# Hybrid diffusion block on 8 cores: rotation tables ahead of the modulation's columns, the C stack stored in one transfer per tile, third buffers, states 8 slots behind, and the GLU's inputs loaded in parts

## The chip, the cores and the metric

The kernel runs on all 8 cores of one Trainium2 chip. Each core computes one latent request of 1024 tokens and four context requests of 256 tokens, with the same weights. The cores don't exchange data. The metric is the device time of the slowest core in microseconds.

## The reference, cut to what matters

```python
def trunk_layer(x, mod, h0_f, h0_b, p):
    shift_m, scale_m, gate_m, shift_f, scale_f, gate_f = jnp.split(mod, N_MOD, axis=-1)
    h = rmsnorm(x, p["g_pre_mix"]) * (1.0 + scale_m) + shift_m
    proj = h @ p["w_in"]                                     # 2048 -> u_a, v_a, u_b, 1024 each
    u_a, v_a, u_b = jnp.split(proj, [D_CHUNK, 2 * D_CHUNK], axis=-1)
    y_a = chunk_mlp_mixer(u_a, v_a, p["chunk_w_s"], p["chunk_b_s"], p["chunk_g_v"])
    y_b, hf, hb = s5_mixer(u_b, ...)                         # 64 groups, both directions, then a GLU
    mix = jnp.concatenate([rmsnorm(y_a, p["g_out_a"]), rmsnorm(y_b, p["g_out_b"])], axis=-1) @ p["w_out"]
    x = x + gate_m * rmsnorm(mix, p["g_post_mix"])
    h = rmsnorm(x, p["g_pre_ffn"]) * (1.0 + scale_f) + shift_f
    f = jnp.square(jax.nn.relu(h @ p["w_ff1"])) @ p["w_ff2"]
    x = x + gate_f * rmsnorm(f, p["g_post_ffn"])
    return x, hf, hb

# mod = silu(c) @ w_ada + b_ada (2048 -> 6 * 2048), for the latent's c and for c_ctx
# chunk mixer:  z = w_s[h] @ rmsnorm(v)[chunk of 128] + b_s;  y_a = u * z
# s5_mixer:     h[t] = lam_bar * h[t-1] + b_bar * u[t]  (complex, forward and backward);
#               y = gelu(Re(C_f h_f + C_b h_b) + d * u);  y_b = y * sigmoid(y @ w_glu + b_glu)
```

## The kernel before, in words

Every engine runs a program written out by hand, in order, and waits on semaphores. SyncE (SP) issues the transfers of activations and constants, GpSimd (POOL) those of the weights, which it also converts to bf16. A barrier of all five engines stands between the stages.

**Start.** The modulation's first 32 pieces of `w_ada` (512 KB each) come through a ring of 4 buffers; TensorE multiplies them as they land (`mods`). Meanwhile VectorE and GpSimd build the B stack tile by tile (`gen_b`, tiles gt = 0 to 7), TensorE flips it (`flip_b`, semaphore `bt`), and VectorE adds the position embedding to the eight latent tiles `XS` (`pos`). Then come four things:
- 16 **tables** (c = 0 to 15) of sines and cosines of the state's rotation. For each, VectorE makes four passes over 516 columns (the product `tt` and the three of `turns`), ScalarE a `Sin` twice into `TAB[c % 2]`, and SP stores it to `rec1_d` (516 KB).
- Four **turns** q = 0 to 3: half of one sequence's tokens each, normalised and transposed on TensorE by a product with `DIAG`, which VectorE makes from the mean square (`start_rms`), and evicted by ScalarE with the modulation's scale and shift (`turned`). Turns 0 and 1 are of the latent tiles. For 2 and 3 SP loads the context's tiles (`xload`, 4 each) into the same `XS`, and ScalarE squares them (`squares`).
- The **C stack**, eight tiles of `CSB[gt % 2]`: VectorE makes a part with `gen_c`, GpSimd another, ScalarE a negated copy (`act_cs`). SP stores each tile to `rec2_d`. Tile gt waits until the store of tile gt - 2 has landed (`cs_free`).
- Eight **strips**, which TensorE makes from C and B (`strips(gt)`, all in PSUM bank 4), VectorE copies to `STRP` (`dve_strip`), and SP stores to `kst_d`.

**Main loop**, slots t = 0 to 75. Slots 0 to 31 make v (16 matmuls of 512 columns), slots 32 to 63 make U and Z of the chunk mixer. From slot `LAG` = 12 on there are also the states s = t - LAG: `states`, VectorE's `step` (rotation, scan, rotation back), and every second slot `out` and `gelu`, whose result SP stores to `y_d` (`store_y`). `ub_of(t)` puts the four matmul groups of each u_b tile 8 slots ahead of its first state. Each of slots 0 to 63 also takes a piece of `w_ada` for the rest of the modulation. A small planner (`wanted`, `free_at`) gives each piece its ring buffer and the slot from which GpSimd may issue it. The barrier of the start lies at slot `LAG`, so slots 0 to 11 run before it. Per head h of the chunk mixer SP loads `WSTF` and `BROW` (`head_load`), and VectorE makes `WSTR` from them (`wst`, L1262).

**GLU.** SP loads all of y (`YG`, eight transfers of 1 MB), ScalarE and VectorE cast it, TensorE multiplies with `w_glu` in 32 tiles i; the sum of squares of half u = 0 is taken at tile 17 (`glu_total`), and its ratio is spread over the later tiles (`glu_quot`, `glu_ratio_act`, `glu_rat`, `glu_mt`).

**Back.** 16 token tiles i: `project(i)` (four blocks nb of 16 matmuls with `w_out`), eviction to `MIX`, norm, gate (`GM`, loaded from `rows_d`), residual, second norm, and `flip`. `w_out`'s blocks 2 and 3 and `GM` go where the halves of `YG` lay, so they wait for the last `glu_mt` of that half. Then the feed-forward layer: 32 groups of ff1 and ff2 (L1718, L1743), TensorE all through.

## Time and profile before

| | us |
|---|---|
| median of 3 runs (range) | 3265.3 (3260.7 to 3643.4) |
| the profiled execution: its own time | 3259.4 |
| its span, slowest core (core 4) | 3257.8 |
| the other cores' spans | 3229.7 to 3257.2 |
| TensorE busy | 2750.6 (84%) |
| VectorE, ScalarE, GpSimd busy | 1765.0, 713.6, 708.8 |

| stage of core 4 | from | to |
|---|---|---|
| start, up to the last turn | 0 | 336 |
| slots 0 to 11 | 336 | 444 |
| slots 12 to 31 (v) | 444 | 599 |
| slots 32 to 63 (U, Z) | 599 | 895 |
| slots 64 to 75 (states alone) | 895 | 963 |
| GLU | 967 | 1078 |
| projection and norms | 1078 | 1380 |
| feed-forward | 1380 | 3258 |

Times within a trace count from the start of the span. In a line of the timeline, the bracket at the end is the idle time of that engine before the instruction, and what ended it. Two of the three runs lie within 0.2% of each other; the profiled execution is 6 us under the median.

### The profile page before, as it was taken

To read this page: it belongs to the slowest core of one execution; us is meant where nothing else is said; L and a number is where in the kernel's file an instruction comes from. 1 tells how busy PE (TensorE), PEld (TensorE's weight loads), DVE (VectorE), ACT (ScalarE), POOL (GpSimd) and SP (SyncE) were. 2 spreads that over 40 slices of the span, in tenths; PEclk is the share of its full clock that TensorE was granted. 3 is DMA by queue.
4 is the path that set the end of the run, shared out by engine and by line. 5 is a ranking of instruction groups with operands and counts; after the bars stand their busy time and mean duration, and the time that the engine had idled before them with its cause. 6 is when DMAs were issued, how large, how long until landed. Compare 5 with 4: busy or idle time off the path is not lost.

```text
span 3257.8 us, 44370 instructions; the slowest of 8 cores (3229.7 to 3257.8 us)
## 1 busy us (share of the span) xinstructions
PE 2750.6 (84%) x14899; PEld 1320.4 (41%) x14899; DVE 1765.0 (54%) x2671; ACT 713.6 (22%) x1253; POOL 708.8 (22%) x569
## 2 busy tenths in 40 slices
PE   1444779878846599999999999999789999999994
PEld 1244434434422254444444444444334444444441
DVE  6744435666676666614535454545815454545358
ACT  1246323323315444441010101000120001010100
POOL 3614523354523222200000000000310000000004
PEclk9997889988858899999999999999889999999997
DMA  9978779988736643275556565555686565656554
GB/s 218 208 169 187 123 120 169 167 134 140 142 92 162 123 148 127 114 127 75 78 78 78 78 76 80 71 79 72 155 168 78 73 82 70 81 72 79 78 78 181
DMA packets 364729, 376.92 MB, mean 116 GB/s; under 512 B 78992, under 2 KB 307152, under 8 KB 352480
## 3 DMA queue, kind: packets, MB, share of 16 engines
q0 software_dynamic: 263024, 207.63, 47.7%
q1 hardware_dynamic: 101488, 166.45, 16.1%
q8 instruction: 130, 2.13, 0.3%
q14 instruction: 87, 0.71, 0.1%
HBM read 507.40 MB, written 74.25 MB: 179 GB/s over the span
## 4 chain that ended last, share of the span: by engine, by line
PE 66%; DMA 11%; DVE 9%; issue 5%; POOL 3%; ACT 2%; SPq 2%; DVEq 0%; POOLq 0%; ACTq 0%
PE PS L1718 26%; PE PS L1743 25%; DMA SB<-w_ada 4%; PE PS L1669 4%; PE PS L1016 3%; PE PS L1027 3%; PE PS L1035 1%; DMA SB<-w_ff 1%; PE PS L569 1%; POOL SB L1637 1%; DMA ys<-SB 1%; SPq L378 1%; DMA SB<-brow 1%; DVE SB L1915 1%; DMA SB<-ymix 1%
## 5 line engine op out<-in xcount | busy, mean ns | idle before, releaser
L1743 PE MATMUL PS<-SB 128*128 128x512 bf16 x4096 | 905.1, 383 | 45.9 <-DVE SB L1901 36.4
L1718 PE MATMUL PS<-SB 128*128 128x512 bf16 x4096 | 894.3, 380 | 18.7 <-DMA SB<-w_ff 17.7
L1901 DVE TENSOR_TENSOR SB<-PS,SB 128x512 f32<-128x512 f32 x960 | 654.9, 690 | 144.6 <-DVE SB L1901 100.6
L1743 PEld LDWEIGHTS PS<-SB 128*128 128x128 bf16 x4096 | 402.9, 99 | 543.0 <-issue 70.7
L1718 PEld LDWEIGHTS PS<-SB 128*128 128x128 bf16 x4096 | 401.6, 98 | 506.0 <-issue 26.6
L1889 DVE TENSOR_TENSOR SB<-SB 128x512 bf16<-128x512 f32 x256 | 183.7, 719 | 773.1 <-ACT SB L1830 773.1
L1830 ACT ACTIVATE SB<-PS 128x512 f32<-128x512 f32 x256 | 152.1, 597 | 1471.4 <-PE PS L1718 1471.4
L1557 POOL DMA_DIRECT2D SB<-w_ff x128 | 121.4, 948 | 1608.0 <-PE PS L1718 815.8
L1669 PE MATMUL PS<-SB 128*128 128x512 bf16 x1024 | 229.6, 386 | 14.8 <-ACT SB L1450 6.2
L429 PE MATMUL PS<-SB 128*128 128x2 bf16 x1536 | 53.4, 164 | 152.4 <-DMA SB<-w_ada 152.4
L1669 PEld LDWEIGHTS PS<-SB 128*128 128x128 bf16 x1024 | 101.2, 99 | 138.1 <-issue 24.2
L1016 PE MATMUL PS<-SB 128*128 128x512 bf16 x512 | 135.3, 425 | 23.5 <-SPq L289 17.0
L974 POOL TENSOR_TENSOR SB<-SB 128x512 bf16<-128x512 f32 x64 | 78.0, 1235 | 281.3 <-DVE SB L1251 241.5
L429 PEld LDWEIGHTS PS<-SB 128*128 128x128 bf16 x1536 | 48.2, 100 | 177.1 <-issue 175.0
L1035 PE MATMUL PS<-SB 128*128 128x512 bf16 x512 | 119.2, 387 | 0.0
L1027 PE MATMUL PS<-SB 128*128 128x512 bf16 x512 | 118.4, 385 | 0.0
L1637 POOL TENSOR_TENSOR SB<-SB 128x2048 f32<-128x2048 f32 x16 | 72.1, 4508 | 186.8 <-DVE SB L1856 174.5
L415 POOL DMA_DIRECT2D SB<-w_ada x96 | 74.0, 773 | 128.4 <-PE PS L429 84.1
L1162 ACT ACTIVATE SB<-SB 128x512 f32<-128x512 f32 x64 | 46.1, 722 | 243.0 <-DVE SB L1251 225.9
L1651 POOL TENSOR_TENSOR SB<-SB 128x2048 f32<-128x2048 f32 x16 | 72.2, 4513 | 107.4 <-DVE SB L1926 67.5
L569 PE MATMUL PS<-SB 128*128 128x128 f32 x512 | 71.2, 307 | 27.7 <-DVE SB L861 16.0
L1016 PEld LDWEIGHTS PS<-SB 128*128 128x128 bf16 x512 | 52.3, 107 | 91.9 <-issue 50.2
(189 smaller groups left out, 2415.4 us busy)
## 6 DMA issues: line engine op xcount, KB each, us to landing
SB<-w_ff POOLq DMA_DIRECT2D x128, 1024.0 KB, 11.7
SB<-w_ada POOLq DMA_DIRECT2D x96, 512.0 KB, 13.6
SB<-xp SPq DMA_DIRECT2D x16, 1024.0 KB, 6.2
ys<-SB SPq DMA_DIRECT2D x16, 1024.0 KB, 4.7
yp<-SB SPq DMA_DIRECT2D x16, 1024.0 KB, 3.9
SB<-rec SPq DMA_DIRECT2D x32, 386.0 KB, 4.7
rec<-SB SPq DMA_DIRECT2D x16, 516.0 KB, 3.4
SB<-xs SPq DMA_DIRECT2D x8, 1024.0 KB, 28.1
```

The lines of the kernel that those rows point to most:

```text
L569: mm = e.matmul(PS[b][:, t * 128:(t + 1) * 128], lhsT=XS[(q % 2) * 4 + t][:, k * 128:(k + 1) * 128], rhs=DIAG[t], start=True, stop=True)
L1016: mm = e.matmul(p[:, :], lhsT=wv[:, k, :], rhs=HT[u][:, k, h * 512:(h + 1) * 512], start=(k == 0), stop=(k == 15))
L1027: mm = e.matmul(p[:, :], lhsT=HT[u][:, k, n * 128:(n + 1) * 128], rhs=WV[cb][:, k, :], start=(k == 0), stop=(k == 15))
L1035: mm = e.matmul(p[:, :], lhsT=wv[:, k, :], rhs=HT[u][:, k, hf * 512:(hf + 1) * 512], start=(k == 0), stop=(k == 15))
L1557: C("ffp_%d" % (p % 3), 16).inc(e.dma_start(out=dst, in_=src), p)
L1637: done.inc(e.tensor_tensor(out=XT[i % 2][:, :], in0=XT[i % 2][:, :], in1=MIX[i % 2], op=ALU.add), ("x1", i))
L1669: mm = e.matmul(PS[nb][:, :], lhsT=HTU[u][k][:, t * 128:(t + 1) * 128], rhs=WO[nb][:, k, :], start=(k == 0), stop=(k == 15))
L1718: mm = e.matmul(PS[(G * 8 + i) % 4][:, :], lhsT=wv[:, k, (cc % 2) * 128:(cc % 2 + 1) * 128], rhs=HTU[u][k][:, th * 512:(th + 1) * 512], st ...
L1743: mm = e.matmul(PS[4 + n % 4][:, :], lhsT=AT[G % 2][:, cc, t * 128:(t + 1) * 128], rhs=wv[:, cc, (nb % 2) * 512:(nb % 2 + 1) * 512], start ...
L1830: done.inc(e.activation(out=RT[n % 4], in_=PS[n % 4][:, :], func=AF.Relu), ("relu", G, i))
L1889: done.inc(e.tensor_tensor(out=AT[G % 2][:, cc, th * 512:(th + 1) * 512], in0=R, in1=R, op=ALU.mult), ("sq", G, i))
L1901: done.inc(e.tensor_tensor(out=fsl, in0=PS[4 + n % 4][:, :], in1=fsl, op=ALU.add), ("f", G, n))
```

## The change

Seven edits, all of order, buffers and transfers; the arithmetic is the same.
1. The 16 tables stand ahead of the modulation's scale (`SCM`), of `start_rms(0)` and of all turns, on VectorE and on ScalarE. The context's tiles are loaded after all tables: four after turn 0, four after turn 1 and the first C store.
2. `rec2_d` has rows of 864 columns, so a tile of the C stack is stored whole, by one transfer in place of eight. `strips(0)` to `strips(4)` come among the turns, `strips(5)` to `(7)` in slots 0 to 2; `STRP` has two buffers (the second in `FSR`).
3. `LAG` is 8: 72 slots, states 8 slots behind, the barrier at slot 8. The load of the first half of v's weights (`WV[0]`) moves behind tile 4 of the C stack on GpSimd.
4. `WSTF` and `BROW` have three buffers, and `head_load` runs 4 slots earlier.
5. Six of the eight loads of `YG` are issued in slot 66, the load of `w_glu` in slot 64.
6. In the GLU `glu_total(0)`, `glu_quot`, `glu_ratio_act`, `glu_rat` and `glu_mt` come one or two tiles earlier.
7. In the back stage the projections of tiles 0 and 1 go half by half: (0, nb 0 and 1), (1, nb 0 and 1), (0, nb 2 and 3), (1, nb 2 and 3); `flip(0)` follows. ScalarE makes the second half's `glu_mt` ahead of the evictions (1, 0), (1, 1), (0, 2), (0, 3).

VectorE at the end of the position work, before: the modulation's columns (L805, L806), the mean squares and `DIAG` (L855 to L861), and then the tables' four passes (L701 to L707).

```order
L803 TENSOR_TENSOR SB<-SB 128x1024
L805 COPY SB<-PS 128x64
L806 SCALAR_TENSOR_TENSOR SB<-SB 128x32
L855 TENSOR_TENSOR SB<-SB 128x4
L857 RECIPROCAL SB<-SB 128x4
L861 TENSOR_SCALAR SB<-SB 128x128 x4
L701 TENSOR_TENSOR SB<-SB 128x516
```

The same place of the changed kernel: the first table behind the position work, with its four passes; and then the end of the last table with what follows it.

```order
L808 TENSOR_TENSOR SB<-SB 128x1024
L706 TENSOR_TENSOR SB<-SB 128x516
L710 TENSOR_SCALAR SB<-SB 128x516
L711 SCALAR_TENSOR_TENSOR SB<-SB 128x516
L712 SCALAR_TENSOR_TENSOR SB<-SB 128x516
```

```order
L712 SCALAR_TENSOR_TENSOR SB<-SB 128x516
L820 COPY SB<-PS 128x64
L821 SCALAR_TENSOR_TENSOR SB<-SB 128x32
L858 TENSOR_TENSOR SB<-SB 128x4
L860 RECIPROCAL SB<-SB 128x4
L864 TENSOR_SCALAR SB<-SB 128x128 x4
L829 TENSOR_TENSOR SB<-SB 128x576
```

The copy that waits for the modulation (L805, now L820) moved from ahead of all 16 tables to behind them.

SP at the end of the main loop and the start of the GLU, before (L892 loads a C stack, L925 stores y, L1309 loads YG):

```order
L887 DMA SB<-rec 128x772
L892 DMA SB<-rec 128x768
L925 DMA ymix<-SB 8x16x128 x4
L892 DMA SB<-rec 128x768
L925 DMA ymix<-SB 8x16x128 x4
L892 DMA SB<-rec 128x768
L925 DMA ymix<-SB 8x16x128 x12
L1309 DMA SB<-ymix 128x2x1024 x4
L1312 DMA rows<-SB 64x128
L1314 DMA ns<-SB 128x512
L1309 DMA SB<-ymix 128x2x1024 x4
```

And now:

```order
L890 DMA SB<-rec 128x772
L1317 DMA SB<-ymix 128x2x1024 x6
L895 DMA SB<-rec 128x864
L928 DMA ymix<-SB 8x16x128 x4
L895 DMA SB<-rec 128x864
L928 DMA ymix<-SB 8x16x128 x4
L895 DMA SB<-rec 128x864
L928 DMA ymix<-SB 8x16x128 x12
L1317 DMA SB<-ymix 128x2x1024
L1328 DMA rows<-SB 64x128
L1330 DMA ns<-SB 128x512
L1317 DMA SB<-ymix 128x2x1024
```

Six loads of 1 MB moved ahead of the last three loads of C stacks and the last stores of y; two stay behind the barrier.

ScalarE between the GLU and the back stage, before (L1765 evicts a projection, L1450 is the root of the ratio, L1458 is `glu_mt`):

```order
L1765 ACTIVATE SB<-PS1,SB 128x512
L1450 ACTIVATE SB<-SB 128x512 x2
L1765 ACTIVATE SB<-PS2,SB 128x512
L1765 ACTIVATE SB<-PS3,SB 128x512
L1535 ACTIVATE SB<-SB 128x1
L1458 ACTIVATE SB<-SB 128x8x8x16 x8
L1765 ACTIVATE SB<-PS0,SB 128x512
```

And now:

```order
L1782 ACTIVATE SB<-PS1,SB 128x512
L1465 ACTIVATE SB<-SB 128x512 x2
L1473 ACTIVATE SB<-SB 128x8x8x16 x8
L1782 ACTIVATE SB<-PS0,SB 128x512
L1782 ACTIVATE SB<-PS1,SB 128x512
L1782 ACTIVATE SB<-PS2,SB 128x512
L1782 ACTIVATE SB<-PS3,SB 128x512
L1550 ACTIVATE SB<-SB 128x1
```

The eight `glu_mt` moved from behind the evictions of blocks 2 and 3 to ahead of them.

The diff, cut to its core:

```diff
-    rec2_d = scratch("rec2", [32, 128, 768], BF16)
+    rec2_d = scratch("rec2", [32, 128, 864], BF16)
...
-    WSTF = [carve(A_W, 128) for _ in range(2)]
-    BROW = [carve(A_W, 128) for _ in range(2)]
+    WSTF = [carve(A_W, 128) for _ in range(3)]
+    BROW = [carve(A_W, 128) for _ in range(3)]
-    REC2 = [carve(A_WORK, 384).bitcast(BF16) for _ in range(3)]
+    REC2 = [carve(A_WORK, 432).bitcast(BF16) for _ in range(3)]
-    LAG = 12
+    LAG = 8
-    STRP = carve(A_GEN, 240).bitcast(BF16).rearrange("p (a n) -> p a n", a=2)
+    STRP = [x.bitcast(BF16).rearrange("p (a n) -> p a n", a=2) for x in (carve(A_GEN, 240), FSR[:, 0:240])]
...
-            if c in (7, 15):
-                e.wait_ge(pe_.sem, pe_["T", c // 8])
-                for i in range(4):
-                    xload(e, 8 + c // 8 * 4 + i)
+        e.wait_ge(pe_.sem, pe_["T", 0])
+        for i in range(8, 12):
+            xload(e, i)
         for gt in range(8):
             e.wait_ge(dv.sem, dv["cs", gt])
             e.wait_ge(po.sem, po["cs", gt])
             e.wait_ge(ac.sem, ac["cs", gt])
-            for d in range(2):
-                for g in range(4):
-                    dst = rec2_d[4 * gt + g, :, d * 384:(d + 1) * 384].rearrange("p (w m) -> p w m", w=3)
-                    C("st_cs%d" % (gt % 2), 16).inc(
-                        e.dma_start(out=dst, in_=CSB[gt % 2][:, g, d, :, 16 - 16 * d:144 - 16 * d]), gt)
+            C("st_cs%d" % (gt % 2), 16).inc(e.dma_start(out=rec2_d[4 * gt:4 * gt + 4].rearrange("g p x -> p g x"),
+                                                        in_=CSB[gt % 2].rearrange("p g d w m -> p g (d w m)")), gt)
+            if gt == 0:
+                e.wait_ge(pe_.sem, pe_["T", 1])
+                for i in range(12, 16):
+                    xload(e, i)
             if gt >= 1:
                 strip_store(e, gt - 1)
...
-            if gt == 1:
+            if gt == 4:
                 pe_ = C("s_pe")
                 e.wait_ge(pe_.sem, pe_["T", 2])
                 C("ld_wv0", 16).inc(e.dma_start(out=WV[0], in_=cols(w_in, 1024, 512)), "wv")
-            if gt >= 3:
-                pool_pieces(e, 2 * gt - 6, 2 * gt - 4)
-        pool_pieces(e, 10, LAG)
+            if gt >= 5:
+                pool_pieces(e, gt - 4, gt - 3)
+        pool_pieces(e, 4, LAG)
 
     def pool_pieces(e, t0, t1):
 
         for i in range(32, len(psrc)):
             if t0 <= psrc[i][4] < t1:
                 piece(e, i)
-        if t0 <= 5 < t1:
+        if t0 <= 4 < t1:
...
         turn(0)
         turn(1)
         strips(0)
+        strips(1)
         turn(2)
-        strips(1)
+        strips(2)
+        strips(3)
         turn(3)
-        strips(2)
+        strips(4)
...
-        start_root(e, 0)
         for c in range(16):
-            if c == 8:
-                start_root(e, 1)
             e.wait_ge(dv.sem, dv["tturn", c])
             if c >= 2:
                 tab, po = C("st_tab%d" % (c % 2), 16), C("s_pool")
@@ -636,14 +635,20 @@
             e.wait_ge(dv.sem, dv["tabs", c])
             done.inc(e.activation(out=tb[:, :, 0, :], in_=TBK[c % 2].rearrange("p (g n) -> p g n", g=4), func=AF.Sin, scale=-TWO_PI,
                                   bias=HPI), ("cos", c))
-            turned(e, c // 8, range(2 * (c % 8), 2 * (c % 8) + 2))
-        for gt in range(3):
-            act_cs(e, gt)
-            if gt < 2:
-                for t in range(4):
-                    squares(e, 8 + 4 * gt + t)
-                start_root(e, 2 + gt)
-                turned(e, 2 + gt, range(16))
+        start_root(e, 0)
+        turned(e, 0, range(16))
+        act_cs(e, 0)
+        start_root(e, 1)
+        turned(e, 1, range(16))
+        for q in (2, 3):
+            for t in range(4):
+                squares(e, 4 * q + t)
+            act_cs(e, 2 * q - 3)
+            start_root(e, q)
+            if q == 2:
+                act_cs(e, 2)
+            turned(e, q, range(16))
+        act_cs(e, 4)
...
-        e.wait_ge(pe_.sem, pe_["mod", 31])
-        step(e.tensor_copy(out=MODT[:, 0:32, :], in_=PS[0][:, 0:64].rearrange("p (k v) -> p k v", v=2)))
-        step(e.scalar_tensor_tensor(out=SCM, in0=MODT[:, 16:32, :], scalar=1.0, in1=GPM.unsqueeze(2).to_broadcast([128, 16, 2]),
-                                    op0=ALU.add, op1=ALU.mult), "scm")
-        start_rms(e, 0, step)
 
         e.wait_ge(po.sem, po["bs", 7])
         e.wait_ge(pe_.sem, pe_["bt", 7, 1])
         for c in range(16):
-            if c == 8:
-                start_rms(e, 1, step)
             r8 = R8[:, 4 * c:4 * c + 4].unsqueeze(2).to_broadcast([128, 4, 129])
             ix = IDX.unsqueeze(1).to_broadcast([128, 4, 129])
             if c >= 2:
                 e.wait_ge(ac.sem, ac["cos", c - 2])
             tt(TBF[c % 2].rearrange("p (g n) -> p g n", g=4), r8, ix, ALU.mult)
             turns(TBF[c % 2], TBK[c % 2], ("tturn", c), ("tabs", c))
+        e.wait_ge(pe_.sem, pe_["mod", 31])
+        step(e.tensor_copy(out=MODT[:, 0:32, :], in_=PS[0][:, 0:64].rearrange("p (k v) -> p k v", v=2)))
+        step(e.scalar_tensor_tensor(out=SCM, in0=MODT[:, 16:32, :], scalar=1.0, in1=GPM.unsqueeze(2).to_broadcast([128, 16, 2]),
+                                    op0=ALU.add, op1=ALU.mult), "scm")
+        start_rms(e, 0, step)
 
         for gt in range(8):
             for d in range(2):
@@ -830,8 +833,8 @@
                     e.wait_ge(ac.sem, ac["cs", gt - 2])
                 step(e.tensor_tensor(out=CSB[gt % 2][:, :, d, 0, :].rearrange("p g (n h) -> p g n h", n=9), in0=t1, in1=t2,
                                      op=ALU.add), ("cs", gt))
-            if gt < 2:
-                start_rms(e, 2 + gt, step)
+            if gt in (0, 2, 4):
+                start_rms(e, 1 + gt // 2, step)
...
                 head_load(1)
-            if t >= 37 and t % 4 == 1 and t < 61:
+                head_load(2)
+            if t >= 37 and t % 4 == 1 and t < 57:
                 e.wait_ge(dv.sem, dv["Z", t - 34])
-                head_load((t - 29) // 4)
+                head_load((t - 25) // 4)
+            if t == 66:
+                e.wait_ge(pe_.sem, pe_["U", 31])
+                for k in range(2):
+                    sy = C("st_y2_%d" % k, 16)
+                    e.wait_ge(sy.sem, sy[24 + k])
+                for u in range(2):
+                    for q in range(3):
+                        yg_load(e, u, q)
...
             if t == 64:
                 pool_acc(e, 31)
+                e.wait_ge(pe_.sem, pe_["ada", 95])
+                C("ld_wg", 16).inc(e.dma_start(out=WG, in_=cols(w_glu, 0, 1024)), "wg")
...
-            if t % 2 == 1 and t < 10:
-                strips((t + 5) // 2)
+            if t < 3:
+                strips(5 + t)
...
+    def yg_load(e, u, q):
+        C("ld_yg%d" % (u * 4 + q), 16).inc(
+            e.dma_start(out=YG[u][:, 2 * q:2 * q + 2, :], in_=y_d[u, 2 * q:2 * q + 2].rearrange("o p n -> p o n")), "yg")
...
-            for q in range(4):
-                C("ld_yg%d" % (u * 4 + q), 16).inc(
-                    e.dma_start(out=YG[u][:, 2 * q:2 * q + 2, :], in_=y_d[u, 2 * q:2 * q + 2].rearrange("o p n -> p o n")), "yg")
+            yg_load(e, u, 3)
...
-            if i == 17:
+            if i == 16:
                 glu_total(e, 0)
...
-            if i == 20:
+            if i == 18:
                 glu_ratio_act(e, 0)
-            if 21 <= i < 29:
-                glu_mt(e, 0, i - 21)
+            if 19 <= i < 27:
...
-            if i == 18:
+            if i == 17:
                 glu_quot(e, 0)
-            if 20 <= i < 28:
-                glu_rat(e, 0, i - 20)
+            if 18 <= i < 26:
...
-        for i in range(16):
-            project(i)
-            if i >= 1:
-                flip(i - 1)
+        for nbs in ((0, 1), (2, 3)):
+            project(0, nbs)
+            project(1, nbs)
+        flip(0)
+        for i in range(2, 16):
+            project(i, range(4))
+            flip(i - 1)
...
-            if (i, nb) == (0, 2):
+            if i == 1 and nb == 0:
                 glu_ratio_act(e, 1)
-            if i == 1 and nb == 0:
                 for o in range(8):
                     glu_mt(e, 1, o)
...
+            if i == 0:
+                for n, nb in ((0, 0), (0, 1), (1, 0), (1, 1), (0, 2), (0, 3)):
+                    evict(n, nb)
+            elif i == 1:
+                evict(1, 2)
+                evict(1, 3)
+                normed(0)
+            else:
+                if i < 16:
+                    evict(i, 0)
+                    evict(i, 1)
+                normed(i - 1)
+                if i < 16:
+                    evict(i, 2)
+                    evict(i, 3)
```

## Rows read from the trace of the kernel before

**Rows 1.** Busy time by stretch: each engine's us (x instructions), clock, DMA share, GB/s.
```profile
336.00:444.00 108.00, 71.82 (x709) 38.84 (x703) 35.33 (x37) 23.25 (x50) 46.61 (x37) 0.82 0.83 131
484.00:599.00 115.00, 109.57 (x853) 52.52 (x852) 63.92 (x128) 39.67 (x91) 33.19 (x34) 0.97 0.98 171
599.00:895.00 296.00, 242.82 (x1839) 119.55 (x1837) 197.06 (x306) 97.01 (x186) 150.29 (x130) 0.90 0.84 142
1140.00:1380.00 240.00, 230.47 (x1164) 117.68 (x1165) 163.02 (x335) 114.10 (x222) 65.09 (x15) 0.99 0.36 130
```

**Rows 2.** Timeline of VectorE around the tables: start, length, line, idle before.
```profile
200.93 0.22 DVE L805 COPY SB<-PS 128x64 f32<-128x64 f32 x1 [32.07 <-PE PS L429]
...
210.56 0.70 DVE L701 TENSOR_TENSOR SB<-SB 128x516 f32<-128x516 f32 x1 [0.17 <-DVE SB L707]
...
213.61 0.69 DVE L701 TENSOR_TENSOR SB<-SB 128x516 f32<-128x516 f32 x1 [0.17 <-ACT SB L634]
...
280.59 0.17 DVE L855 TENSOR_TENSOR SB<-SB 128x4 f32<-128x4 f32 x1 [11.29 <-ACT SB L667]
```

**Rows 3.** Timeline of TensorE from the last flip to slot 0.
```profile
179.71 1.80 PE L537 MATMUL PS<-SB 128*128 128x128 bf16 x15
...
284.98 15.87 PE L569 MATMUL PS<-SB 128*128 128x128 f32 x124 [0.35 <-DVE SB L861]
...
336.36 3.61 PE L1027 MATMUL PS<-SB 128*128 128x512 bf16 x16
```

**Rows 4.** Transfers by tile: issuing queue, count, KB, median us to landing.
```profile
rec<-SB SPq DMA_DIRECT2D x16, 516.0 KB, 3.4
...
rec<-SB SPq DMA_DIRECT2D x8, 512.0 KB, 11.1
...
SB<-w_in POOLq DMA_DIRECT2D x2, 2048.0 KB, 23.3
```

**Rows 5.** Timeline of TensorE at slot 12 and at slots 24 and 28.
```profile
444.06 6.11 PE L1016 MATMUL PS<-SB 128*128 128x512 bf16 x16 [17.04 <-SPq L289]
...
545.12 3.61 PE L1027 MATMUL PS<-SB 128*128 128x512 bf16 x16
...
565.16 3.61 PE L1016 MATMUL PS<-SB 128*128 128x512 bf16 x16
```

**Rows 6.** Who waits for the head's rows (us, times, longest); TensorE's timeline, slots 44 to 52.
```profile
DVE SB L1262 <- DMA SB<-brow: 34.1, 5, 14.9
...
717.83 5.76 PE L1016 MATMUL PS<-SB 128*128 128x512 bf16 x16 [0.26 <-ACT SB L1133]
...
776.52 0.59 PE L1043 MATMUL PS<-SB 128*128 128x128 bf16 x4 [6.00 <-ACT SB L1148]
...
791.86 0.57 PE L429 MATMUL PS<-SB 128*128 128x2 bf16 x16 [3.49 <-DMA SB<-w_ada]
...
792.72 5.87 PE L1016 MATMUL PS<-SB 128*128 128x512 bf16 x16 [0.29 <-ACT SB L1133]
```

**Rows 7.** Timeline of TensorE in slots 64 to 75.
```profile
931.51 0.64 PE L1057 MATMUL PS<-SB 128*64 128x256 bf16 x4 [4.00 <-DVE SB L1241]
...
941.06 0.64 PE L1057 MATMUL PS<-SB 128*64 128x256 bf16 x4 [4.01 <-DVE SB L1241]
```

**Rows 8.** Timeline of TensorE and ScalarE at the GLU's first tile; the chain there.
```profile
996.02 25.64 PE L1384 MATMUL PS<-SB 128*128 128x512 bf16 x112 [18.55 <-ACT SB L1413]
...
981.04 1.08 ACT L1413 ACTIVATE SB<-SB 128x1024 bf16<-128x1024 f32 x1
...
969.13 25.51 DMA SB<-ymix
```

**Rows 9.** Timeline of VectorE at the GLU's end; the chain up to the first gate.
```profile
1097.81 9.12 DVE L1524 TENSOR_TENSOR SB<-SB 128x512 f32<-128x512 f32 x15 [0.29 <-ACT SB L1450]
...
1081.06 23.22 DMA SB<-w_out
...
1120.85 6.18 DMA SB<-rows
```

60 lines of the change are left out of this document (27 added, 33 removed).

## Prediction

> **What bounds the kernel now.** I read the stretches first [rows 1]. From 1140 us on TensorE is busy 230 of 240 us, and the edits touch none of its work there: that part moves as a block. All that can be won lies before it. In slots 0 to 11 TensorE works 72 of 108 us; in slots 32 to 63 it works 243 of 296 us, with the transfer engines busy at 0.84. So the timelines of these places come next, and there I look only at the bracket of idle time and at what ended it. VectorE stands still for 32 us ahead of its copy of the modulation (L805), while the tables behind it need no modulation [rows 2]. TensorE waits 17 us for the barrier ahead of slot 12 [rows 5]. In the U slots it waits for ScalarE, which waits for VectorE, which waits for the head's rows [rows 6]. At the GLU it waits 18.6 us for the cast of the last part of y [rows 8]. The chain shows the load of `w_out`, and then that of the gate's rows [rows 9].
>
> **Part 1, tables and turns.** The last flip ends at 181.5 us (179.71 + 1.80) [rows 3], so the tables may start there in place of 204. A table takes 3.05 us (213.61 - 210.56) [rows 2]; sixteen take 49 us and would end at 230. But from 181 to about 200 the last pieces of `w_ada` still come in, and a table is made into one of two buffers. A store of this size landed after 3.4 us with the transfers free (the tables themselves), and after 11.1 us beside the load of `w_ada` (the B tiles) [rows 4]. With 11.1 us and some 1.4 us for the two `Sin`, a pair costs 12.5 us in place of 6.1, for as long as `w_ada` loads, which the stores themselves stretch to about 206. Five tables instead of eight are then done: 7 us lost, and the tables end at 237. Ends of that price: 0 (all stores at 3.4 us) and 51 us (all at 11.1 us: 8 x 12.5 = 100 for the stage). I take 7, since the tables of before, made with `w_ada` over, ran unhindered.
> Now the turns, which no longer overlap the tables. From the mean square to the first product 4.4 us (280.59 to 284.98); 16 us for a turn of 128 products (15.87 for 124) [rows 2, 3]. So turn 0 runs from 241 to 257, turn 1, some 3 us of eviction, root and `DIAG` later, from 260 to 276, the squares of the context's tiles take 11 us as before (VectorE's 11.29 idle) [rows 2], and 3 more bring turn 2 to about 290, against 285 now. Turn 3 has the same squares ahead of it, without `strips(1)` between. Slot 0 starts near 339, against 336.4 [rows 3]. What the tables win in the 32 us of idle time, the turns give back.
>
> **Part 2, to the first state.** Slot 12 starts at 444.1 [rows 5], 108 us after slot 0, of which 72 are work [rows 1]. Slots 0 to 7 with the same four u_b groups have four v slots fewer, 4.0 us each (3.61 and about 0.4 for the piece) [rows 3], and two strips: 54 us of work. The 36 us of waiting were for the strips and the barrier, that is for C tiles whose stores took eight transfers. One transfer of 884 KB, at the tables' 516 KB in 3.4 us [rows 4], lands in 6 us and stays hidden behind the slot before the strip that needs it. Two waits of 1 us for GpSimd's part of tiles 6 and 7 remain. `WV[0]` is now issued only behind tile 4, near 314; at 23.3 us to landing [rows 4] it comes at 337, a few us before v needs it. First state: 339 + 55 = 394, so -50. Bounds -62 (no table stall, no wait) and -35 (stall 15, `WV[0]` late).
>
> **Part 3, slots with v.** There are 24 left in place of 20. A v slot with states takes 5.0 us (565.16 - 545.12 = 20.0 for four) [rows 5], so +20. The second half of v's weights, loaded before slot 12 until now, moves into this stretch, whose transfers are already busy at 0.98 [rows 1]: +5. Bounds +20 and +35. Step 2 counted these four slots as gone, here they come back: the nearer barrier by itself is worth only the tail, below.
>
> **Part 4, U slots.** Eight slots take 74.9 us (717.83 to 792.72) [rows 6]. In each such period one head's rows come late, as they are issued in the slot of their use: 6.0 us of idle TensorE, then 3.5 us for a piece of `w_ada` that GpSimd issued late because it waited for the scan, then u_b at a cold clock (5.87 us in place of 3.61). That is 12 to 13 us, three times, 38 in all; VectorE shows 34.1 us of these waits [rows 6]. With the rows loaded four slots earlier, some 20 us, the wait is gone. What is late next is `w_ada`: the transfers' 0.84 of 296 us are 249 us of work [rows 1], so this stage can't fall much under 255. I take -30, nearer to the full gain, because slots 16 to 31 ran at a transfer share of 0.98 with TensorE busy 95% [rows 1]. Bounds -40 and -5.
>
> **Part 5, the tail.** States alone take 4.8 us a slot (9.55 for two) [rows 7], on VectorE. Four fewer: -19. Against it, six loads of 1 MB now stand on SP's queue ahead of the last three C loads and the last five stores of y. Eight took 25.5 us [rows 8], so six block the queue for 19. A C stack issued a slot later is needed three slots on, 14 us later: 2 to 5 us late. I take -17; bounds -19 and 0.
>
> **Part 6, GLU.** After the barrier ScalarE's first cast could start at 981.04 as before, and four casts of 1.08 us end at 985.4; TensorE starts there in place of 996.02 [rows 8]: -10.5. `w_glu` is covered by the tail. The steps moved one or two tiles earlier only shorten the wait for the quotient: -3, bounds -6 and +2.
>
> **Part 7, back.** The last `glu_rat` ends at 1106.9, so a `glu_mt` directly behind it ends at 1108.0. Now the last ends at 1120.85, since it stands behind the eviction of block 3, which waits for `w_out` [rows 9]. The gate's rows are loaded after it: 12.8 us earlier. The projections of tile 1 fill TensorE's wait meanwhile, and blocks 2 and 3 of tile 0 come in time as `w_out` is issued some 4 us sooner. I take -12; bounds -16 (the whole chain moves) and -6 (eviction of block 3 becomes the last thing).
>
> **The sum.** -50 + 25 - 30 - 17 - 10.5 - 3 - 12 = -97.5 us, on 3259.4: 3162 us. The profiled execution lies 6 us below the median of the runs, so the forecast is 3168. The bounds together give -134 and -17.
>
> **A rule beside the trace.** The 11.1 us of a store beside `w_ada` is also that of a store with a 1 MB store of the same queue ahead of it [rows 4]. The Trainium skill, DMA: Bandwidth & Descriptors, section Queues, rings and completion order, says that a DMA engine takes packets in turn from the queues that have work for it. By that rule a table's store would at most double, to 6.8 us, the stall would be 3 us, and the sum -101. The same section says that descriptors of one ring are taken in order: by that, the stores and C loads behind the loads of y wait for them in full, and part 5 comes to its bad end.
>
> **Rivals.**
> - Transfers bound slots 8 to 63. For it: shares of 0.98 and 0.84, and every piece that now comes in less time. Against it: TensorE at 95% under 0.98. It gives part 4 only -5 and part 3 +35: 3168 + 35 = 3203, within 2%. Chance 0.12.
> - The tail's queue: the six loads hold up stores and C loads in full, and the last C loads end late. Part 5 becomes 0 and the GLU's start gains half: 3168 + 22 = 3190. Chance 0.13.
> - Slower than before: the tables' stores are held up all through, since every turn, square and context load now stands behind the last table. The stage costs 8 x (landing + 1.4) us and the gain of 97 is used up from a landing of 18 us on (8 x 19.4 = 155, against 56 in my sum). At 20 us it is 3168 + 115 = 3283. The rows speak against it, 3.4 and 11.1 us [rows 4]. Chance 0.05.
> - The change does not do what it says: head loads still late behind SP's other work, or the context's tiles late behind turn 0. Each alone leaves 25 us: 3193. Chance 0.1.
>
> **How the numbers follow.** My forecast with its own spread, 3140 to 3190, has 0.6. From no change a measurement can tell about 2%, 65 us, so the line lies at 3200. The first and third rival are above it, and some of the last: faster 0.8, within 2% 0.14, slower 0.06. The range is 3125 to 3215; it leaves out the slower rival and the ends where all bounds meet.
>
> **What would show it.** In the changed profile: VectorE without idle time at 181 to 200 and the tables' end near 237; turn 2 near 290; slot 0 near 339 and the first state near 394; no wait for `SB<-brow`; the U slots in about 266 us; no wait above 10 us for the cast; the gate's rows some 34 us after the GLU's last tile, where it was 47. I am wrong if ScalarE waits for `rec<-SB` at most tables, if `w_ada` waits grow in the U slots, or if `WV[0]` comes after 343.

## The result, and the profile after

The changed kernel takes 3220.4 us (median of 10 runs, beside 3265.7 of the kernel before on the same chip): a ratio of 0.987, interval 0.984 to 0.990. That is 1.3% or some 45 us faster, half of what was forecast (3168, range 3125 to 3215), and outside the range. In some executions of either kernel one die runs at a lower clock and the time is longer (3525 and 3629 us in two of these ten); every ratio here leaves those out. The slowest core in the profile is again core 4, with a span of 3210.2 us.

Busy time by stretch of core 4 of the changed kernel, columns as in [rows 1]: slots 0 to 7, the v slots with states, the U slots, the tail, the GLU.

```profile
343.00:418.00 75.00, 50.94 (x470) 26.63 (x468) 17.13 (x21) 16.12 (x34) 24.85 (x21) 0.87 0.85 143
418.00:598.00 180.00, 168.05 (x1253) 79.26 (x1254) 93.87 (x189) 59.69 (x136) 49.08 (x51) 0.95 0.90 158
598.00:872.00 274.00, 239.79 (x1859) 118.91 (x1857) 202.32 (x306) 97.16 (x183) 149.84 (x128) 0.93 0.93 158
872.00:937.00 65.00, 16.09 (x118) 7.22 (x118) 43.91 (x74) 11.41 (x25) 19.26 (x16) 0.53 0.64 182
937.00:1040.00 103.00, 79.24 (x325) 35.05 (x326) 72.22 (x71) 59.16 (x85) 45.63 (x35) 0.87 0.36 75
```

The U slots took 274 us where [rows 1] had 296, but the transfers are now busy at 0.93. The tail is a stretch of its own here: TensorE works 16 of 65 us.

To see each stage apart from the luck of one core, I took from the timeline of all eight cores the first matmul of each stage. Slot 0 begins with a matmul of v before the change, and with one of u_b after it (u_b comes 8 slots ahead of the first state, and so from slot 4 to slot 0). Medians over the cores, in us:

| stage | before | after | difference | forecast |
|---|---|---|---|---|
| start, to slot 0's first matmul | 333.4 | 341.5 | +8.2 | +3 |
| slot 0, to the first state's matmul | 116.1 | 85.3 | -30.8 | -53 |
| v slots, to the first matmul of U | 139.9 | 169.5 | +29.6 | +25 |
| U slots, to the last product of Z | 289.3 | 262.0 | -27.3 | -30 |
| tail, to the GLU's barrier | 72.3 | 67.5 | -4.8 | -17 |
| barrier to the GLU's first tile | 28.1 | 18.6 | -9.5 | -10.5 |
| GLU tiles | 83.3 | 80.8 | -2.5 | -3 |
| back, to the first ff1 | 296.6 | 285.6 | -11.0 | -12 |
| feed-forward | 1880.1 | 1882.0 | +1.9 | 0 |

Five of the nine rows are right within 3 us. Slots 0 to 7 miss 22 us, the tail 12, the start and the v slots 5 each: together 44 of the 51 that are missing.

TensorE's timeline on the changed core 4, with idle time and releaser in brackets: the turns 0 and 2, the barrier, the first state.

```profile
241.86 17.38 PE L569 MATMUL PS<-SB 128*128 128x128 f32 x128 [36.95 <-DVE SB L864]
...
293.91 16.98 PE L569 MATMUL PS<-SB 128*128 128x128 f32 x128 [9.90 <-DVE SB L864]
...
418.64 5.23 PE L1030 MATMUL PS<-SB 128*128 128x512 bf16 x16 [20.16 <-POOLq L289]
430.84 0.41 PE L1071 MATMUL PS<-SB 128*64 128x256 bf16 x4 [3.52 <-DMA SB<-ub]
```

Turn 0 at 242 and turn 2 at 294 are close to the forecast (241, 290), and slot 0 came at 343.1 (339). TensorE was at the barrier at 398.5, as forecast too (394), and then stood there for 20 us. GpSimd's timeline tells why: L493 issues WV[1], the second half of v's weights, and the next thing that GpSimd does comes 23 us later.

```profile
395.90 1.16 POOL L493 DMA_DIRECT2D SB<-w_in  x1
419.01 0.75 POOL L415 DMA_DIRECT2D SB<-w_ada  x1 [21.95 <-issue]
```

The chain of the changed kernel (start, length, what), at the table stores, at this barrier and in the tail:

```profile
186.39 12.08 DMA rec<-SB
199.93 5.73 DMA rec<-SB
...
395.91 22.28 POOLq L289
...
903.50 18.11 DMA SB<-rec
```

The first two are the stall of the tables that the forecast put at 7 us in all. VectorE stood 5.50 and 1.34 us:

```profile
199.96 0.70 DVE L706 TENSOR_TENSOR SB<-SB 128x516 f32<-128x516 f32 x1 [5.50 <-ACT SB L636]
207.15 0.70 DVE L706 TENSOR_TENSOR SB<-SB 128x516 f32<-128x516 f32 x1 [1.34 <-ACT SB L636]
```

The third is GpSimd's `drain` in `barrier` (L289). The fourth is the C stack's load in the tail. SyncE's and TensorE's timelines there, and VectorE's:

```profile
892.51 10.88 SPq L1317 DMA_DIRECT2D SB<-ymix  x6
903.50 3.93 SPq L895 DMA_DIRECT2D SB<-rec  x1
907.53 6.72 SPq L928 DMA_DIRECT2D ymix<-SB  x4
```

```profile
922.16 0.58 PE L1089 MATMUL PS<-SB 128*128 128x256 bf16 x2 [20.65 <-DMA SB<-rec]
...
937.24 5.42 PE L1377 MATMUL PS<-SB 128*128 128x512 f32 x8 [3.97 <-SPq L289]
954.12 31.33 PE L1399 MATMUL PS<-SB 128*128 128x512 bf16 x136 [7.85 <-ACT SB L1428]
```

```profile
925.31 0.69 DVE L1252 TENSOR_TENSOR SB<-PS,SB 128x512 f32<-128x512 f32 x1 [12.12 <-PE PS L1071]
```

TensorE's 20.65 us cost VectorE, which sets the pace here [rows 7], 12.12. All eight cores show both waits, 20.2 to 23.3 us at the barrier and 18.7 to 21.1 in the tail.

### The profile page after: what moved, and what is told of

Its sections match the earlier page's. It is cut to its first block, busy times and chain, and to the rows that moved or that the text cites. A ratio compares the mean times of both kernels' runs of the same rounds, so it can differ in the third digit from the quotient of the medians.

```text
span 3210.2 us, 44319 instructions; the slowest of 8 cores (3176.4 to 3210.2 us)
## 1 busy us (share of the span) xinstructions
PE 2734.0 (85%) x14899; PEld 1311.5 (41%) x14899; DVE 1788.1 (56%) x2671; ACT 715.1 (22%) x1249; POOL 716.7 (22%) x569
## 3 DMA queue, kind: packets, MB, share of 16 engines
q1 hardware_dynamic: 80112, 168.02, 16.2%
## 4 chain that ended last, share of the span: by engine, by line
PE 69%; DMA 11%; DVE 8%; issue 4%; POOL 4%; ACT 2%; POOLq 1%; SPq 1%; DVEq 0%; ACTq 0%
PE PS L1736 26%; PE PS L1761 26%; DMA SB<-w_ada 4%; PE PS L1684 4%; PE PS L1030 3%; PE PS L1041 2%; DMA SB<-w_in 2%; PE PS L569 2%; DMA SB<-w_ff 2%; PE PS L1049 2%; POOL SB L1652 1%; POOL SB L437 1%; DVE SB L1940 1%; DVE SB L1926 1%; DMA SB<-w_out 1%
## 5 line engine op out<-in xcount | busy, mean ns | idle before, releaser
L1926 DVE TENSOR_TENSOR SB<-PS,SB 128x512 f32<-128x512 f32 x960 | 655.8, 690 | 143.6 <-DVE SB L1926 107.8
L1761 PEld LDWEIGHTS PS<-SB 128*128 128x128 bf16 x4096 | 402.6, 99 | 551.0 <-issue 77.8
L1736 PEld LDWEIGHTS PS<-SB 128*128 128x128 bf16 x4096 | 402.0, 98 | 505.6 <-issue 27.1
L1030 PE MATMUL PS<-SB 128*128 128x512 bf16 x512 | 127.9, 407 | 38.9 <-POOLq L289 20.2
L1684 PEld LDWEIGHTS PS<-SB 128*128 128x128 bf16 x1024 | 100.8, 99 | 129.2 <-issue 13.8
L569 PE MATMUL PS<-SB 128*128 128x128 f32 x512 | 68.4, 303 | 60.9 <-DVE SB L864 60.9
L429 PEld LDWEIGHTS PS<-SB 128*128 128x128 bf16 x1536 | 47.8, 99 | 164.6 <-issue 163.1
L1252 DVE TENSOR_TENSOR SB<-PS,SB 128x512 f32<-128x512 f32 x64 | 43.9, 685 | 93.5 <-PE PS L1071 92.8
```

The lines of the kernel that those rows point to most:

```text
L569: mm = e.matmul(PS[b][:, t * 128:(t + 1) * 128], lhsT=XS[(q % 2) * 4 + t][:, k * 128:(k + 1) * 128], rhs=DIAG[t], start=True, stop=True)
L1030: mm = e.matmul(p[:, :], lhsT=wv[:, k, :], rhs=HT[u][:, k, h * 512:(h + 1) * 512], start=(k == 0), stop=(k == 15))
L1684: mm = e.matmul(PS[nb][:, :], lhsT=HTU[u][k][:, t * 128:(t + 1) * 128], rhs=WO[nb][:, k, :], start=(k == 0), stop=(k == 15))
L1736: mm = e.matmul(PS[(G * 8 + i) % 4][:, :], lhsT=wv[:, k, (cc % 2) * 128:(cc % 2 + 1) * 128], rhs=HTU[u][k][:, th * 512:(th + 1) * 512], st ...
L1761: mm = e.matmul(PS[4 + n % 4][:, :], lhsT=AT[G % 2][:, cc, t * 128:(t + 1) * 128], rhs=wv[:, cc, (nb % 2) * 512:(nb % 2 + 1) * 512], start ...
L1926: done.inc(e.tensor_tensor(out=fsl, in0=PS[4 + n % 4][:, :], in1=fsl, op=ALU.add), ("f", G, n))
```

## Experiments

Ratios are to the kernel before, with the 95% interval. "First state", "first U" and "tail" are the marks of the table above, medians over the cores of one profile. The same code varies here from one profile to another: five profiles with the changed kernel's own start have the first state at 425.6 to 432.9 and the first U slot at 598.2 to 606.8. So a few us of such a difference between two profiles mean nothing.

| run | ratio | first state | first U | tail |
|---|---|---|---|---|
| changed kernel | 0.987 (0.984 to 0.990) | 427.0 | 598.2 | 67.5 |
| e1 WV[1] behind the barrier | 0.982 (0.977 to 0.988) | 412.6 | 594.8 | 69.3 |
| e2 GLU loads in pairs | 0.986 (0.981 to 0.992) | 427.5 | 605.5 | 65.2 |
| e3 both | 0.986 (0.981 to 0.990) | 413.5 | 593.2 | 65.3 |
| e4 memset for the drain | 0.985 (0.980 to 0.989) | 417.8 | 591.6 | 66.9 |
| e5 before, heads' loads alone | 0.997 (0.995 to 0.998) | 454.0 | 592.9 | 72.3 |
| e6 changed, w_ada halved | 0.979 (0.977 to 0.981) | 420.7 | 576.5 | 71.6 |
| e7 before, w_ada halved | 0.991 (0.988 to 0.994) | 435.3 | 568.0 | 72.3 |
| e8 e3, w_ada halved | 0.975 (0.959 to 0.991) | 406.9 | 564.3 | 68.0 |
| e9 GLU loads on ScalarE's queue | 0.989 (0.986 to 0.993) | 427.1 | 599.1 | 64.2 |
| e10 three GLU loads | 0.985 (0.982 to 0.989) | 425.6 | 601.0 | 62.6 |
| e11 tables back | 0.989 (0.986 to 0.992) | 436.8 | 603.6 | 68.4 |
| e12 half the tables back | 0.989 (0.980 to 0.997) | 418.1 | 596.6 | 66.9 |
| e13 e12, e4 and e10 | 0.984 (0.981 to 0.987) | 420.7 | 598.7 | 63.1 |
| e14 LAG 12 | 0.991 (0.989 to 0.993) | 457.4 | 600.1 | 76.4 |
| e15 GLU loads in the GLU | 0.985 (0.983 to 0.987) | 432.9 | 606.8 | 57.9 |
| e16 e12, e4 and e15 | 0.980 (0.977 to 0.983) | 408.1 | 584.4 | 57.5 |
| e17 e1 and e15 | 0.982 (0.979 to 0.986) | 412.0 | 590.6 | 57.7 |

### The barrier (e1, e4)

The edits are cut to their core.

```diff
 def pool_pieces(e, t0, t1):            # e1
-    if t0 <= 4 < t1:
-        C("ld_wv1", 16).inc(e.dma_start(out=WV[1], ...), "wv")
 def pool_main(e):
         pool_pieces(e, t, t + 1)
+        if t == LAG + 1:
+            C("ld_wv1", 16).inc(e.dma_start(out=WV[1], ...), "wv")
```

> The changed kernel, with one load moved: GpSimd issues the second half of V's weights (WV[1], 2 MB) in its own work of the first state slot, behind the barrier, where the changed kernel issues it just ahead of the barrier. Theory A: GpSimd's drain at slot 8's barrier lasts until that load has landed (22.3 us in the trace of the changed kernel, TensorE idle 20.2). Then the barrier's wait falls to under 4 us, the first state slot begins at 398 to 402 us, and the time is 15 to 20 us under the changed kernel, near 3202. Rival: the loads of slots 0 to 7 bound this stretch, so that the wait only moves; then the barrier passes early, but the slots up to 63 wait for WV[1] and WU, the first U slot still begins near 597 and the time stays within 5 us of 3220. Second rival: the drain waits for something else of GpSimd's; then the 20 us stay at the barrier.

```diff
 def barrier(e, me):                    # e4
-    mine.inc(e.drain())
+    mine.inc(e.memset(SMALL[:, 239:240], 0.0) if me == "pool" and not mine.n else e.drain())
```

> The changed kernel, with the drain that GpSimd makes at the first barrier replaced by a memset of a few elements, all loads in their old places. It tells what GpSimd waits for. Theory A in its narrow form: it is the drain that waits for the queued weight load; then the barrier's 20.2 us go although WV[1] is still issued ahead of it, the first state slot begins near 399 and the time is 15 to 20 us under the changed kernel, as with the load moved. Rival: GpSimd is busy for 20 us with issuing the load's descriptors (2 MB, 128 rows), whatever follows it; then the memset comes as late as the drain did, the 20 us stay and so does the time (within 5 us).

TensorE's timeline at the barrier in e1, and then in e4 (core 4 of either):

```profile
399.72 5.79 PE L1030 MATMUL PS<-SB 128*128 128x512 bf16 x16 [7.66 <-POOLq L289]
412.77 0.64 PE L1071 MATMUL PS<-SB 128*64 128x256 bf16 x4 [3.80 <-DMA SB<-ub]
```

```profile
394.82 3.61 PE L1030 MATMUL PS<-SB 128*128 128x512 bf16 x16 [1.72 <-ACTq L289]
416.94 0.64 PE L1071 MATMUL PS<-SB 128*64 128x256 bf16 x4 [15.06 <-DMA SB<-ub]
```

Theory A holds, in its narrow form: in e4 the load stands where it stood, and only the drain is gone, and with it the wait for GpSimd. The drain lasts as long as the load ahead of it: in the changed kernel the 2 MB of WV[1] landed 21.4 to 24.3 us after their issue on the eight cores, and the drain lasted 22.2 to 25.0, on each core some 0.8 more than its load took. In e1 it is a piece of `w_ada` that is still on its way (9.8 us to landing), and that costs TensorE 7.7. In e4 core 4 passed the barrier at 394.8, where the forecast had it: the other waits ahead of this barrier are gone indeed. The load of WV[1] in the changed kernel (KB, us to landing), and the drain in the chain of e1:

```profile
SB<-w_in POOLq DMA_DIRECT2D x1, 2048.0 KB, 21.5
...
388.72 10.54 POOLq L289
```

In e4 TensorE then waits 15 us for the first states' input (`SB<-ub`, 11 to 15 on the eight cores, 1.2 to 4.0 in e1, where the 2 MB come later), so that only 9 us of the 20 come out at the first state, against 14 in e1. Neither time can be told from the changed kernel's by its interval alone.

### Do the transfers bound slots 8 to 63? (e6, e7, e8)

In the main loop each piece of `w_ada` loads half its rows, and the matmuls read these twice.

```diff
-        return cols(w_ada, q * 512, 512)[:, kq * 4:(kq + 1) * 4, :]
+        return cols(w_ada, q * 512, 512)[:, kq * 4:kq * 4 + (4 if n < 32 else 2), :]
```

> The changed kernel, with each piece of w_ada in the main loop loaded by half (256 KB in place of 512; the matmuls read the loaded half twice, so the second part of the modulation is wrong). TensorE's work is the same; 16 MB of transfers are gone from slots 0 to 63. Theory T (transfers bound this stretch): the stretch from slot 0 to the last U slot, 525 us on the slowest core, falls to 475 to 495, and the time to 3165 to 3185. Rival (TensorE and the chain of the scan bound it, with the waits for w_ada and w_in only filling gaps): it falls by under 15 us, and the time stays above 3205.

> The kernel before with the same halved pieces of w_ada. Its waits in this stretch were for the barrier and for the head's rows, not for w_ada. Theory T: the kernel before gains much less from fewer transfers than the changed one, 5 to 25 us, so that between the two halved kernels the change is worth 70 to 95 us (the forecast said 97), against 45 with full transfers. Rival: both gain the same, and the change is worth 45 us there too; then the forecast's sum is wrong for another reason.

> The changed kernel with WV[1] issued behind the barrier, the GLU inputs loaded in pairs, and the main loop's pieces of w_ada halved (so the second part of the modulation is wrong). With full transfers the earlier first state (median over the cores 413.5 against 427.0) was given back by the first U slot (593.2 against 598.2). Theory T (transfers bound slots 8 to 63): with half of w_ada the lead of 10 to 14 us is kept: first state near 407, first U slot near 563 to 568 against 576.5 of the changed kernel with halved pieces, and the time 8 to 14 us under that one's 3192. Rival (the states' own chain on VectorE bounds it): the first U slot stays at 573 to 577 and so does the time.

Loading half of these 32 MB shortened the changed kernel's v slots from 169.5 to 155.5 us and its U slots from 262.0 to 252.0, the kernel before's from 139.9 to 132.0 and from 289.3 to 270.6. So transfers do cost time in this stretch, some 24 to 27 us in either kernel. But the time of the changed kernel fell by 26 us only (0.979), between the two expectations, so it isn't all theirs. Where e7 was to tell the two apart, the rival won: 39 us between the halved kernels (0.991 and 0.979), as with full loads, and not 70 to 95. In e8 the lead of 14 us at the first state, over e6, is still 12 at the first U slot. With full loads, e1 and e3 lead four profiles with an unchanged start (the changed kernel, e2, e9, e10) by 14 at the first state (413.1 against 426.8) and by 7 at the first U slot (594.0 against 601.0). So the transfers seem to take back about half of an earlier start; with first U slots that lie up to 9 us apart for the same start, this half is rough. I had thought nearly all of it, from one profile of either.

Transfers of the changed core 4 between 418 and 872 us, by queue (packets, MB, share of the 16 engines), and two of the tiles loaded by GpSimd:

```profile
q0 software_dynamic: 57408, 35.66, 61.0%
q1 hardware_dynamic: 43726, 35.62, 30.4%
...
SB<-w_ada POOLq DMA_DIRECT2D x54, 512.0 KB, 10.2
...
SB<-w_in POOLq DMA_DIRECT2D x14, 512.0 KB, 14.7
```

Both queues move the same bytes, but GpSimd's takes twice the time: 621 bytes a packet (35.66 MB by 57,408) against 815. With the engines at 0.90 to 0.93 the core gets 158 GB/s. The Trainium skill, DMA: Bandwidth & Descriptors, section Bandwidth, gives about 358 GB/s for each of two cores that stream together. By that figure this stretch has room for twice as much; here the engines' time runs out first. In the tail of the same core, with larger packets, engines that are as busy move twice as much (the size of the packets by itself wasn't varied):

```profile
903.00:925.00 22.00, 2.84 (x22) 1.38 (x22) 9.57 (x17) 1.73 (x4) 2.60 (x3) 0.50 0.93 334
...
q1 hardware_dynamic: 2988, 6.82, 80.8%
```

That is 334 GB/s at a share of 0.93, with 2283 bytes a packet on SyncE's queue (6.82 MB by 2988).

### The tail (e2, e9, e10, e15)

```diff
 if t == 66:                            # e2: t in (66, 68, 70), both u, one q each
     for u in range(2):                 # e9: the same loop, in ScalarE's program
         for q in range(3):             # e10: u = 0 only; u = 1 behind the last slot
             yg_load(e, u, q)           # e15: none; all eight in the GLU
```

> The changed kernel, with its six GLU input loads of slot 66 spread: two at slot 66, two at 68, two at 70. Theory B: the C stack's load in the tail lands 18 us after its issue because the six loads stand ahead of it in SyncE's queue (TensorE idle 20.65 us there). With two ahead instead of six it lands within 8 us, TensorE's idle time there falls to 5 to 9 us, the GLU starts 10 to 15 us earlier in the span or, if its inputs then come late, 5 to 10, and the time is 7 to 15 us under the changed kernel. Rival: the tail is bound by the landing of the C stack's stores, as before the change (18.55 us); then the wait stays at 17 to 21 us and the time within 3 us of the changed kernel, or above it if the GLU's first tile then waits for inputs.

> The changed kernel, with the six GLU input loads of slot 66 issued by ScalarE on a queue of its own, in place of SyncE. Theory B1 (the C load waits because it stands behind the six loads in one queue): its landing falls from 18 to 4 to 9 us, TensorE's wait of 20.65 us falls under 8, and the tail ends 10 to 15 us earlier; the time falls by 5 to 15 us. Rival B2 (the six loads take the transfer engines' whole bandwidth, whatever the queue): the C load still lands after 15 us or more, and the time stays within 5 us of the changed kernel.

> The changed kernel, with only the three loads of the GLU's first half in slot 66, and the other three behind the loop's last C load. The second half is needed some 40 us after the GLU begins. Whether the loads hold the C stack by their queue or by bandwidth (spread over three slots, or on ScalarE's queue, the waits only moved), half the bytes in the tail should cost half: TensorE's wait of 20.65 us for the C stack falls to 8 to 12, the tail shortens by 8 to 12 us, the GLU's first tile comes as late behind the barrier as now (16.9), and the time falls by 6 to 12 us. Rival: the tail's 67 us are set by VectorE's scans, and the wait for the C stack hides behind them: within 3 us.

> The changed kernel with part 5's loads undone: all eight loads of YG behind the barrier of the GLU, as before the change. The tail then has no load to wait for: 8 slots of 4.8 us and 15 behind them, 53 to 56 us in place of 66.5 (median), and the start of the GLU takes 28 us again in place of 19: together 1 to 5 us shorter than now. So the time is within 5 us of the changed kernel's, rather under it, which says that the loads in the tail bring nothing. Rival: the tail keeps 62 us or more for another reason (SyncE's stores of y), and the time rises by 4 to 9 us.

Spread in pairs (e2), the waits for the stack came to 6 to 9 us on four cores and to 11 to 27, in two to four parts, on the others, where it had been one of 19 to 21; and VectorE waited 12 to 15 us for SyncE at the GLU's barrier, where it had been 6.5. The tail lost 2 us. With three loads in place of six (e10) the one wait is 11 to 12 us and the tail 62.6. With the six loads on ScalarE's queue (e9) the stack's load wasn't faster but slower. The chain of e9, core 4, and its transfers at that time:

```profile
879.71 28.20 DMA SB<-rec
...
880.00:908.00 28.00, 4.05 (x30) 1.56 (x26) 21.95 (x39) 3.98 (x8) 5.40 (x5) 0.50 0.98 311
```

So B1 falls: the load is late without the six loads ahead of it in its queue. 216 KB took 28 us beside six loads of another queue, and 26.2 to 28.6 on all eight cores, with the transfer engines busy at 0.98. This fits B2, that the engines' time is what runs out. It says little against the second half of the rule that I had set beside the trace, as the part came to its bad end; but the order in one queue is not needed for it. The load also took longer than the turns of its first half would make it: three queues have work here (the six loads, GpSimd's with the 2 MB of `w_glu`, and SyncE's), and three times the 5.1 us median of these loads in slots 8 to 63 would be 15, an estimate that takes all packets as equal. How much of the 28 us is due to the stores of y, which stood ahead of it in its own queue, wasn't tried.

e15 took the loads out. TensorE's timeline at the end of its tail (core 4):

```profile
902.63 0.59 PE L1081 MATMUL PS<-SB 128*128 128x256 bf16 x2 [5.37 <-DVE SB L1233]
910.90 0.58 PE L1081 MATMUL PS<-SB 128*128 128x256 bf16 x2 [5.87 <-DVE SB L1233]
917.27 6.07 PE L1370 MATMUL PS<-SB 128*128 128x512 f32 x8 [3.96 <-SPq L289]
936.22 4.00 PE L1392 MATMUL PS<-SB 128*128 128x512 bf16 x11 [8.10 <-ACT SB L1421]
```

No wait for the stack, VectorE sets the pace as in [rows 7], and the tail is 57.9 us, 14.4 under the kernel before, although the 2 MB of `w_glu` still come in it. The whole time can't be told from the changed kernel's (0.985 beside 0.987; this profile's start was 4 us later). And the GLU's first tile came 18.6 us behind the barrier, exactly as with six loads done in the tail. The loads by tile (count, KB, median us to landing), around the GLU's start in the kernel before, and then in e15:

```profile
SB<-ymix SPq DMA_DIRECT2D x8, 1024.0 KB, 20.5
SB<-w_glu POOLq DMA_DIRECT2D x1, 2048.0 KB, 26.6
```

```profile
SB<-ymix SPq DMA_DIRECT2D x8, 1024.0 KB, 10.1
```

In the kernel before the eight loads of y ran beside the 2 MB of `w_glu`. With `w_glu` gone to slot 64 they land in half the time, and the other engines' work at the GLU's start hides them. So the gain at the GLU's start comes with that one line; the six early loads add nothing to it and cost some 10 us in the tail.

### One part alone, or undone (e5, e11, e12, e14)

> The kernel before with the change's part 4 alone: three buffers for the head's rows (WSTF, BROW) and their loads four slots earlier. Theory T (transfers bound slots 8 to 63 on the slow cores): the waits for brow go, but waits for w_in and w_ada take their place; the U slots fall by 10 to 20 us, and the time by as much, to 3246 to 3256. Rival (the forecast's own step): nothing takes their place, the U slots fall by 25 to 38 us, to 3228 to 3240.

Part 4 alone took 12 us off the U slots (289.3 to 277.4) and 11 off the time. The waits for the rows are gone, the last 15 us of the 27 came only with the rest of the change. TensorE's waits in the U slots of core 4, first of the kernel before and then of e5:

```profile
PE PS L429 <- DMA SB<-w_ada: 28.6, 10, 5.7
PE PS L1043 <- ACT SB L1148: 19.9, 3, 9.2
...
PE PS L429 <- DMA SB<-w_ada: 21.2, 7, 5.1
PE PS L1017 <- DMA SB<-w_in: 12.0, 3, 6.3
...
PE PS L1036 <- DMA SB<-w_in: 1.9, 2, 1.6
```

The time fell as theory T had it. Its reading of the waits holds in part: those for `w_in` are new, but those for `w_ada` fell. In all, TensorE of core 4 waited 35 us for weights in place of 29, and the 20 us for ScalarE, which had waited for the rows through VectorE, went.

> The changed kernel without its part 1: the 16 tables stand behind the modulation's columns again, interleaved with turns 0 and 1 as before the change; all else as changed. The forecast's step 2 put the win of the tables' place itself at nothing (slot 0 at 339 against 336) and the win of the stage on the C stack's single transfers and the nearer barrier. If so, slot 0 comes at 333 to 340 and the first state within 5 us of the changed kernel's, and the time stays within 5 us of it. Rival: the C stack, which follows the tables, now ends 20 to 30 us later and the strips with it, the first state comes 10 to 20 us later, and the time rises by as much less what slots 8 to 63 give back.

> The changed kernel, with eight tables ahead of the modulation's columns and eight behind, these interleaved with turn 0. The tables of the changed kernel take 56 us, up to 237, and turn 0 starts at 242, though the modulation is there at some 205. Now turn 0 starts near 215 and runs beside tables 8 to 15, slot 0 comes 10 to 20 us earlier (324 to 332), and so does the first state. If slots 8 to 63 are bound by transfers, the transfers start earlier with it and most of it is kept: time 5 to 15 us under the changed kernel. Rival: ScalarE's order (two Sin, then two evictions) slows tables and turn alike, as before the change, and slot 0 comes within 4 us of 343.

With the tables back behind the modulation, slot 0 came 8 us later (349.3 against 341.5) and the time was 8 us longer, within the two intervals; so part 1 is worth 0 to 10 us, the "nothing" of the forecast or little more. Slot 0 of the kernel before came at 333.4, though. The change also sets strips 0 and 1 ahead of turn 2, where only strip 0 stood, and in e11 TensorE waited 16.2 and 7.3 us for the C stack ahead of the first two. So e11 is not the kernel before in this stretch, and the worth of part 1 holds for this order of the strips alone. With eight tables ahead and eight behind, turn 0 began at 215 on core 4 and slot 0 at 333.1, 8 us earlier than with all sixteen ahead; its time (0.989, interval 0.980 to 0.997) shows nothing of it by itself. The edit in VectorE's and ScalarE's programs was

```diff
         for c in range(16):
+            if c == 8:
+                (the modulation's columns, SCM, start_rms(e, 0, step); on ScalarE start_root(e, 0))
...
+            if c >= 8:
+                turned(e, 0, range(2 * c - 16, 2 * c - 14))
```

> The changed kernel with part 3 undone: states 12 slots behind, the barrier at slot 12; the GLU's loads four slots later with it. By the forecast's steps part 3 is worth the tail's four slots, 19 us, less what the loads cost there: the first state comes 20 us later, the first U slot at the same time, and the tail is 15 to 19 us longer. Theory T says that the nearer barrier costs as well: WV[1] and the states' own transfers (12.3 KB a row and slot) come into fewer slots. Then LAG 12 brings the first U slot 5 to 10 us earlier (598 to 590), the tail costs 15 us, and the time is 3 to 12 us above the changed kernel. Rival: 15 to 20 us above it.

`LAG = 12` undoes part 3: first state 30 us later, v slots 28 us shorter, U slots 12 and tail 9 longer, and 15 us more in all (0.991 against 0.987). So the nearer barrier is worth about what the forecast gave it for the tail, though the tail has only 9 of it. Why the U slots gain by it as well stays open.

### Together (e3, e13, e16, e17)

> Both edits: WV[1] issued behind the barrier, and the GLU input loads in pairs over three slots. If theories A and B both hold, their gains lie in different stretches and add: 22 to 35 us under the changed kernel, near 3190. If the one for WV[1] is hidden by the loads of slots 8 to 63, only the gain of the tail is left: 7 to 15. If both are covered: within 5 us of the changed kernel.

> The changed kernel with three edits together: eight tables behind the modulation's columns, beside turn 0; GpSimd's drain at the first barrier replaced by a small memset; only three of the six GLU loads in slot 66. Medians over the cores so far, against the changed kernel: the first state 9 us earlier by the tables and 9 by the barrier, the tail 4 shorter. If transfers take back most of the first two by the first U slot (T: the first U slot came only 2 and 7 us earlier), the sum is 8 to 15 us, near 3208. If they add in full: 20 to 24, near 3198. If the small gains are all within the spread of the slowest core: within 5 us of 3220.

> The changed kernel with three edits: eight tables behind the modulation's columns, the memset for GpSimd's drain at the first barrier, and all eight loads of YG behind the GLU's barrier. Stage medians so far: tail 57.9 in place of 66.5 to 67.5, first U slot 2 to 7 us earlier. If these add: 10 to 16 us under the changed kernel, a ratio to the kernel before near 0.982. If only the tail's is kept: 0.984. If the shorter tail is given back too (the loads then collide with w_glu and the GLU's first tile comes later): 0.987, as the changed kernel.

> The changed kernel with WV[1] issued behind the barrier and all eight loads of YG behind the GLU's barrier; the tables stay where the change put them. First state 14 us earlier, of which 3 are left at the first U slot; the tail 9 us shorter. Ratio near 0.983; 0.987 if the tail's gain is given back in the GLU's start.

e3 joined e1 and e2. Its first state came 14 us earlier and its tail was 2 us shorter, but its time stayed the changed kernel's (0.986), so the 22 to 35 us of two gains that add did not come.

e16 has the lowest time: 3196.1 us against 3265.9 (0.980, interval 0.977 to 0.983), where the changed kernel's interval begins at 0.984; from e17 and e1 (both 0.982) it can't be told. It is some 20 us faster than the change: half the tables behind the modulation, no drain on GpSimd at the first barrier, and no GLU loads in the tail. e13, the same start with three loads in the tail, came to 0.984.

## Why the prediction was wrong, point by point

- **Part 1** (tables, turns): right for the tables, which ended at 237 with the stall as put; the turns and slot 0 came 1 to 4 us late on core 4, and slot 0 8 us later than before in the median, where the step had 3. The Trainium skill's rule of turns (DMA: Bandwidth & Descriptors, Queues, rings and completion order) would have put the stall at 3 us. The trace shows 5.50 and 1.34 us of idle VectorE behind stores of 12.08 and 5.73, nearer to the value taken.
- **Part 2** (to the first state, -50): this step failed. It came to -23. The slots themselves were right (the barrier reached 55 us after slot 0, at 398.5 for 394). The step named "two waits of 1 us for GpSimd's part" and moved on; it did not ask what GpSimd has in flight when it comes to the barrier. The change puts a 2 MB load right ahead of it, and GpSimd's drain waits for its landing: 20.2 us of idle TensorE, of which e1 gave back 14 at the first state. The forecast had even given WV[1] a place, in step 3, as one that "moves into this stretch".
- **Part 3** (+25): mis-sized, +30. It priced four more slots at 5.0 us, from four slots without a wait. The stretch as a whole ran at 7.0 us a slot before and 7.1 after; four slots at that price are 28.
- **Part 4** (U slots, -30): right in size (-27), but less of it by its own cause than the step said: alone, the heads' rows are worth 12 (e5), and without the nearer barrier 12 are lost again (e14), which the step did not count.
- **Part 5** (tail, -17): this step failed, -5. The rival that I gave 0.13 was nearer: "Part 5 becomes 0", though the GLU's start kept its gain. That the C loads would be late I had put at 2 to 5 us, from 19 us of blocked queue and 14 of slack. The load was issued 11 us late, because issuing the six loads took 10.88 us itself, and then took 18.1 us to land. Its mechanism, a queue that is blocked, was half of it: e9 unblocks the queue of these loads and shows engines without time to spare. The four slots were also priced too high: without the six loads they gave 14.4 (e15), not 19.
- **Part 6** (-10.5, -3): right in size (-9.5, -2.5), for the wrong reason. It counted on six loads being done; `w_glu` out of the way does it alone. The step had set `w_glu` aside as "covered by the tail".
- **Part 7** (-12): right in size, -11. VectorE's first gate no longer waits for the gate's rows (14.39 us before). But blocks 2 and 3 did not "come in time": the load of `w_out` ends last now, 26.77 us after its issue, and TensorE waits 7.82 us for it. No run undid this part, so its worth is read from the trace.
- **The sum.** The least of the gains, with every bound at its bad end, is -19.5 and not -17; nothing hangs on it.

By e16, with the drain and the tail mended and the tables halved, the change would have been worth 65 us in 97. The medians of e16 show 8 us of the rest ahead of the first state (408.1 for 400.5) and 11 in the v slots (+36 for +25). The rival "transfers bound slots 8 to 63" (0.12) was half true.

VectorE's first gate before and after, and then the chain of the changed kernel at part 7 and TensorE's waits there:

```profile
1127.12 2.35 DVE L1856 SCALAR_TENSOR_TENSOR SB<-SB 128x2048 f32<-128x2048 f32 x1 [14.39 <-DMA SB<-rows]
...
1074.38 2.35 DVE L1881 SCALAR_TENSOR_TENSOR SB<-SB 128x2048 f32<-128x2048 f32 x1 [0.17 <-DVE SB L1876]
```

```profile
1037.94 26.77 DMA SB<-w_out
...
1064.95 13.23 PE L1684 MATMUL PS<-SB 128*128 128x512 bf16 x48 [7.82 <-DMA SB<-w_out]
1087.53 3.60 PE L1701 MATMUL PS<-SB 128*128 128x128 f32 x16 [9.35 <-ACT SB L1790]
```

## What to carry to other kernels

Where a barrier moves, list what each engine has in flight at its new place, transfers too: a drain on the engine that issues weights waits for them. Price extra slots at the average of their stretch, waits included, and not at the best slot in it. Before loads are moved ahead of a barrier to spare a wait there, look at what else lands at the same time: moving the one large neighbour may do it, and what is moved will cost whoever loads in its new place.

## What the runs showed of the hardware

- GpSimd's drain lasted 22.3 us with a 2 MB load of its own queue in flight, until 0.8 us after the load had landed; a memset in its place did not wait.
- A load of 216 KB landed after 26 to 29 us beside six loads of 1 MB on another queue and one of 2 MB on GpSimd's, after 18 in one queue with the six, and after 5.1 (median) in slots 8 to 63.
- Issuing can take the issuing engine's time: four stores of y took SyncE 2.45 us in the slots before and 6.72 behind the six loads, and the six loads took 10.88.
- With its transfer engines busy at 0.90 to 0.93 core 4 moved 158 GB/s in packets of 621 and 815 bytes (means of the two queues), and at 0.93, with packets of 2283 bytes on the busier queue, 334 GB/s.
- Eight loads of 1 MB landed after a median of 20.5 us beside one of 2 MB, and after 10.1 without it.
